# First half-weight loads moved from SyncE's queue to a queue of ScalarE's

### What is the reference?

```
h = x
for i in range(DEPTH):
    a = rmsnorm(h, attn_norm_g[i])
    z = a @ w_in[i]                      # 1024 -> 2304
    q, k, v, gb, gc, u = jnp.split(z, SPLITS, axis=-1)
    ...
    h = h + mixed @ w_out[i]
    ...
    h = h + (jax.nn.silu(g) * up) @ w_down[i]
    h = h + jax.nn.sigmoid(h @ w_ple_gate[i]) * (p[i] @ w_ple_proj[i])
```

### What was edited?

SyncE's queue now begins with the four input pairs (with the gains behind the first), and then goes on as before with the third job's weights, constants and tables. The four half-weight loads are issued by ScalarE, in the order first halves, second halves, behind its semaphore openings and ahead of its first table load. The semaphores that the loads raise and their sizes are the same.

```
--- before.py
+++ after.py
                 if l == 0:
                     gains = slice(V_ATTN, V_ATTN + KT)
-                    first_w = [w_in[IN_ORDER[l][g]] for g in range(2)]
                     residual(0)
                     sp.dma_start(vc[:, 0, gains], vec[:, 0, gains]).then_inc(gains_set, 16)
-                    for g in range(2):
-                        sp.dma_start(raw[g][:, FIRST_HALF], first_w[g][:, FIRST_HALF]).then_inc(half_in[g], 16)
-                    residual(1)
-                    for g in range(2):
-                        sp.dma_start(raw[g][:, SECOND_HALF], first_w[g][:, SECOND_HALF]).then_inc(raw_in[g], 16)
-                    residual(2)
-                    residual(3)
+                    for n in range(1, KT // 2):
+                        residual(n)
                     w_in_load(l, 2)
...
                       o_low_out, *up_centre, silued, act_hi_made, in_sq):
                 e.open(act)
 
+            for half, landed in ((FIRST_HALF, half_in), (SECOND_HALF, raw_in)):
+                for g in range(2):
+                    w = w_in[IN_ORDER[0][g]]
+                    nc.scalar.dma_start(raw[g][:, half], w[:, half]).then_inc(landed[g], 16)
             act.wait_ge(eps_set, 1)
             nc.scalar.activation(warm[:], eps[:], ACT.Sqrt)
```

### Where does the old version spend its time?

The page is one execution under the profiler, slowest core; times in us unless marked ns, Lnnn a source line. Parts: engine busy times, 40 slices in busy tenths (PEclk is TensorE's granted clock), DMA queues, the critical chain, the costliest instruction groups (busy, mean ns, idle before and its releaser), DMA issues.

```text
span 845.1 us, 11724 instructions; the slowest of 8 cores (840.3 to 845.1 us)
## 1 busy us (share of the span) xinstructions
PE 822.3 (97%) x4429; PEld 697.9 (83%) x4429; DVE 573.3 (68%) x1045; ACT 374.8 (44%) x652; POOL 15.3 (2%) x17
## 2 busy tenths in 40 slices
PE   5999999989999999999999999999999999999998
PEld 3888788868888888888888888888886898999998
DVE  4589998979777777532577777434456875677762
ACT  6356778844444444211344444224223474554441
POOL 0000000000000000000000000000140000000000
PEclk9999999999999999999999999999999999999999
DMA  8352211114233223332233333421129847899991
GB/s 239 123 140 63 76 51 50 51 51 149 60 116 99 88 95 122 105 116 75 75 99 99 90 99 134 162 76 66 50 76 300 273 150 236 261 303 290 297 317 63
DMA packets 52551, 113.72 MB, mean 135 GB/s; under 512 B 5264, under 2 KB 28304, under 8 KB 52240
## 3 DMA queue, kind: packets, MB, share of 16 engines
q1 hardware_dynamic: 52496, 112.98, 42.7%
HBM read 111.22 MB, written 0.44 MB: 132 GB/s over the span
## 4 chain that ended last, share of the span: by engine, by line
PE 85%; DVE 8%; ACT 2%; DMA 2%; issue 1%; SPq 1%; DVEq 0%; ACTq 0%
PE psA L629 10%; PE psB L629 10%; PE psB L631 10%; PE psB L630 10%; PE psA L631 10%; PE psA L630 10%; PE psA L639 7%; PE psB L639 7%; PE psD L968 4%; DMA h<-in_x 1%; DVE w_lo L1531 1%; PE psC L722 1%; PE psC L723 1%; PE psD L733 1%; PE psC L671 1%
## 5 line engine op out<-in xcount | busy, mean ns | idle before, releaser
L1078 ACT CAST w_hi<-raw 128x1024 fp32r<-128x1024 f32 (+1 forms) x92 | 101.0, 1099 | 111.3 <-PE psA L631 63.4
L1531 DVE TENSOR_TENSOR w_lo<-raw,w_hi 128x1024 fp32r<-128x1024 f32 (+1 forms) x92 | 119.5, 1299 | 4.2 <-ACT w_hi L1078 4.0
L629 PE MATMUL psA<-in_hi,w_hi 128*128 128x512 f32 x280 | 111.4, 398 | 10.5 <-DVE w_lo L1755 8.7
L629 PE MATMUL psB<-in_hi,w_hi 128*128 128x512 f32 x280 | 111.2, 397 | 0.0
L630 PE MATMUL psB<-in_lo,w_hi 128*128 128x512 f32 x280 | 109.8, 392 | 0.0
L631 PE MATMUL psA<-in_hi,w_lo 128*128 128x512 f32 x280 | 109.8, 392 | 0.0
L631 PE MATMUL psB<-in_hi,w_lo 128*128 128x512 f32 x280 | 109.6, 392 | 0.0
L630 PE MATMUL psA<-in_lo,w_hi 128*128 128x512 f32 x280 | 109.6, 391 | 0.0
L1392 ACT ACTIVATE mix<-mix,vc 128x512 f32<-128x512 f32 (+1 forms) x88 | 48.9, 556 | 111.0 <-DVE mix L1574 80.7
L629 PEld LDWEIGHTS psA<-in_hi,w_hi 128*128 128x128 f32 x280 | 53.0, 189 | 21.1 <-DVE w_lo L1755 8.7
L631 PEld LDWEIGHTS psB<-in_hi,w_lo 128*128 128x128 f32 x280 | 53.0, 189 | 11.3
(11 more groups left out here) (286 smaller groups left out, 1437.7 us busy)
## 6 DMA issues: line engine op xcount, KB each, us to landing
raw<-in_w_up SPq DMA_DIRECT2D x88, 512.0 KB, 4.0
raw<-in_w_in SPq DMA_DIRECT2D x34, 512.0 KB, 6.7
raw<-in_w_down SPq DMA_DIRECT2D x16, 704.0 KB, 4.1
raw<-in_w_down SPq DMA_DIRECT2D x22, 512.0 KB, 10.7
raw<-in_w_out SPq DMA_DIRECT2D x16, 512.0 KB, 4.4
raw<-in_w_gate SPq DMA_DIRECT2D x16, 512.0 KB, 6.6
h<-in_x SPq DMA_DIRECT2D x4, 512.0 KB, 9.6
mix<-in_w_proj SPq DMA_DIRECT2D x2, 1024.0 KB, 9.1
```

Source lines behind the costliest of these rows:

```text
L629: nc.tensor.matmul(out, hi_w, hi, start=first, stop=False)
L1078: nc.scalar.copy(w_hi[g % PARTS][:].rearrange("p k n -> p (k n)")[:, 0:n], raw[ring_of(l, s, k)][:, 0:n]).then_inc(hi_made[s].sem, 1)
L1531: nc.vector.tensor_tensor(w_lo[i][:].rearrange("p k n -> p (k n)")[:, 0:n], raw[ring_of(l, s, k)][:, 0:n], w_hi[i][:].rearrange("p k n -> ...
```

### How fast was the old version?

| what | before |
|---|---|
| median of 3 runs | 846.99 us (846.2 to 847.13) |
| profiled execution | 846.88 us, span of its slowest core 845.1 us |
| spans of the 8 cores | 840.3 to 845.1 us |
| PE busy | 822.3 us, 97% |
| DVE busy | 573.3 us, 68% |
| ACT busy | 374.8 us, 44% |
| chain that ended last | PE 85%, DVE 8%, ACT 2%, DMA 2% |

### Faster or slower?

New time over old: 1.006, so slower.

The changed kernel takes 851.48 us (850.7 to 853.3, 4 runs) against 846.6 us (845.15 to 847.13, 4 runs) for the kernel before: 1.006 times as long, 95% interval 1.0047 to 1.0075. It is slower, by 4.9 us of the medians. The profiled execution took 850.7 us, its slowest core (core 6) 848.9 us.

The account below looks back on a forecast made before the run. The prediction took the change to act only in the first 25 us, where TensorE waits for data. It added 1.0 us for the late last half weight to 847.0, giving 848.0 us, between 845.0 and 850.4.

Parts of the forecast that it names:

- A second queue moves no byte away; it reorders.: Before TensorE's third step the DMA engines are 0.95 busy at 273 GB/s, so a second queue only changes the loads' order.
- Pair 2 was the last of 2.5 MB in the stream, and it stays so.: Input pair 2, awaited by TensorE's third step, stays last if both queues share evenly, so nothing is gained there.
- If the queues alternate by packet, the last half comes 3.8 us later.: With 2 KB weight against 4 KB input packets, the last half weight comes after 3.0 instead of 2.0 MB, 3.8 us later.
- I take something between, 1.0 us.: Cost chosen for the late last half weight, between 0 and 2.7 us, added to 847.0 us.
- The term for the last half: Loss from the last half weight landing later ahead of pair 2 in ScalarE's order, put at 1.0 us.
- even sharing: Case in which both DMA queues share evenly during the first loads; the late last half then costs 0.
- turns by packet: Case in which the queues alternate by packet: last half 3.8 us later, less 1.12 us slack, costing 2.7 us.
- the upper end: Largest cost considered for the late last half weight, 2.7 us, if the queues alternate by packet.
- The full term: The whole 2.7 us for the late last half weight, instead of the 1.0 us taken.
- A later first start is absorbed by the 1.81 us.: TensorE starting its first matmul later costs nothing, as it stands 1.81 us before its third step anyway.
- The four issues push the table load to about 4 and cost nothing.: ScalarE's four issues, some 0.45 us each, move its table load from 2.15 to about 4, ended before 5.78.
- The strongest way to the other side: TensorE's stand before its third step shrinks and the clock does not fall: 1.4 to 3 us back, 844.5 us; faster overall 0.28.

### Why was the prediction right in its direction and wrong in its size?

The prediction was 848.0 us, between 845.0 and 850.4, most likely slower. The measured 851.48 us is slower, and outside the range.

**The main cause.** The second half weights land later on ScalarE's queue, and ScalarE takes the last of them ahead of input pair 2. TensorE's third step needs the high and low parts of that pair. By the medians over the eight cores the last half is cast from 18.11 instead of 13.04 us and the third step starts at 21.32 instead of 17.21 us. In the changed kernel the third step follows that cast by 3.2 us on every core, so this chain alone sets it; before it was 4.17 us by the medians, with 0.95 us to spare as ScalarE waited for pair 2, and 5.06 us of lateness less 0.95 is the loss of 4.1 us. From the end of the two first jobs on, every core takes one of the same two times, 818.5 or 820.1 us, in both kernels. With all loads as in the changed kernel and only pair 2 taken ahead of the last half, the third step started at 19.2 us.

**The second gate.** Both first halves land later too, and TensorE's first matmul waits for the low part of the first one: 11.66 instead of 8.71 us. In the changed kernel this costs nothing of its own, as TensorE still stood for 0.5 to 2.3 us before the third step on all eight cores. It is what is left when the last half no longer holds the third step. In four kernels this stand, TensorE's wait ahead of its third step, was removed and the late start kept: second halves put back on SyncE's queue, pair 2 taken ahead of the last half, ScalarE's loads issued first, or SyncE's later loads held back. In all of them TensorE first started at 11.1 to 11.6 us and reached its third step at 18.9 to 19.6 us, about 2 us later than the 17.21 of before. The two delays do not add: the later gate counts. Taking the last half out of the way returns 2 of the 4.1 us, and the other 2 only come back with an early start. Whole spans agree: over the cores with a mean clock of 0.99 or more the median was 842.5 us before, 847.35 us changed and 844.45 us with pair 2 taken first.

**"A second queue moves no byte away; it reorders."** Right. In the changed kernel the DMA engines were as busy as before (0.91 of the time from 12.3 to 16 us, 0.95 before). The Trainium skill, in "DMA: Bandwidth & Descriptors", section "Issuing engines are not separate DMA queues", says that transfers started by different engines run on the same 16 DMA engines and interleave. The trace agrees: from 8 to 12 us both queues moved packets, and together they took 0.94 of the 16 engines' time.

**"Pair 2 was the last of 2.5 MB in the stream, and it stays so."** Right as to its time. With pair 2 taken first, its high part started at 15.8 us without a wait, against 15.6 us before. But its transfer was no longer the wait that ended last.

**"If the queues alternate by packet, the last half comes 3.8 us later."** The mechanism was right. From 8 to 12 us SyncE's queue moved 233 packets and ScalarE's 225, with 0.84 against 0.41 MB. With the inputs cut to 2 KB packets too, the last half came at 15.75 instead of 18.11 us. The Trainium skill, in the same page, section "Queues, rings and completion order", says that each DMA engine round-robins between its queues packet by packet, a packet there being a group of descriptors. The nearly equal counts of the trace agree with such turns, if a group holds about as many rows of either queue. The size was wrong in two ways that partly cancel. The last half came 5.1 us later, not 3.8. Of these, 2.7 us are loads that the change let loose: SyncE, rid of the four halves, issued the third weight, the constants and the tables beside them, and with those held back until the second halves had landed the last half came at 15.4 us. What is left, with just the 3 MB in flight that the prediction counted, is 2.3 us at most, where the prediction had 3.8.

**"I take something between, 1.0 us."** This is the step that failed. The term for the last half, 1.0 us in the sum, measured 4.1 us. It was set between 0 for even sharing and 2.7 for turns by packet, though nothing in the rows spoke for even sharing, and the upper end left out SyncE's later loads. The full term would have given 849.7 us, inside the range and still 1.8 us low.

**"A later first start is absorbed by the 1.81 us."** In the changed kernel it was absorbed, but only because the last half came later still, which is luck for this step. The 1.81 us is the stand of one core, the slowest of that profile; the median over the cores was 1.0 us, and two cores had none. The start came 2.95 us later. Had the last half cost only the forecast 1.0 us, the late start would have set the third step, about 2 us late, as in the four kernels above. The prediction had no number for how late the first halves would land.

**"The four issues push the table load to about 4 and cost nothing."** Nearly. It went to 4.99 us, since the four issues took 2.80 us, and the first `in_hi` started at 6.39 instead of 5.78; the first half weight, at 10.53, was far later, so this was on no path.

**The strongest way to the other side** was that the stand would shrink and the clock not fall. The stand did not shrink, since both ends of it moved: 2.34 us on the profiled core, with a granted clock of 0.57 from 22 to 26 us, and 1.5 instead of 1.0 us by the median. In both kernels two of eight cores had the fall, at 1.6 us each; they are those that stood longest, 1.81 and 1.96 us before and 2.04 and 2.34 us after, and no other stood for more than 1.79 us. The sum of this way has a slip: 3 us off 847.0 is 844.0 and not 844.5 us.

**What stays open.** How the late first halves divide between the queue's late beginning (31 packets against 166 from 4 to 6 us) and the turns. Equal packets took 1.5 us off the first start; issuing 1.4 us earlier did not improve it, as the first input's gains then came late. No kernel had a late last half with an early start; that this would cost the full 4.1 us is worked out from the chain of 3.2 us. The median of whole times differs by 4.9 us and the profiled pair of executions by 3.8; which cores have a fall of the clock differs from execution to execution.

### What carries over to other kernels?

Here a second DMA queue was no second path: it took turns with the first, and the queue with the smaller packets got the smaller share of the bytes, a third with 2 KB against 4 KB. Before a critical load is moved to a queue of its own, list what the old queue will issue beside it once it is rid of it, and hold that back if it is not needed yet; one queue in the order of need may be better. A stand that seems to absorb a delay is to be read on all cores. A late start and a late second input are two gates: price each on its own, take the later and not the sum, and expect the other to show once the first is mended.

### What did the runs show of the hardware that was not expected?

A load issued at 2.15 us on ScalarE's queue had moved nothing by 4 us and 31 packets by 6, while SyncE's queue, issued from 0.99 us on, moved 0.91 MB from 2 to 6 us. Issued at 0.73 us instead, ScalarE's queue was the one in front (120 packets against 54 from 2 to 4 us on the profiled core), and SyncE's small load of gains, 4 KB behind 512 KB, was used only at 8.34 us.

From the end of the two first jobs the cores of one run differ by one of two values, 818.4 to 818.6 or 820.0 to 820.1 us, in both kernels. The 1.6 us between them are one more fall of the clock: from 150 to 190 us the granted clock was 0.96 on exactly the cores with the longer time (five before, four changed) and 1.00 on the others, and 0.04 of 40 us is 1.6 us. On core 0 of the kernel before it was 0.64 from 170 to 174 us.

In both kernels TensorE's first nine matmuls start 0.4 to 0.6 us apart and the later ones 0.23 us (from 8.69 us on core 7 before, from 11.92 us on core 6 changed), while the granted clock of the rows is 1.00 in both stretches. The slow stretch came with the first start in both.
